# Summing four modulation quads on GpSimd before TensorE sees them

### What is the reference?

```python
for l in range(DEPTH):
    ctx_out = l < DEPTH - 1
    mod_l = jnp.split((jax.nn.silu(c) @ ada_w[l] + ada_b[l])[:, None, :], N_MOD, axis=-1)
    mod_c = jnp.split(jax.nn.silu(c_ctx) @ ada_w[l] + ada_b[l], N_MOD, axis=-1)
    pl = modulate(rms_norm(xl, norm1_g[l]), mod_l[0], mod_l[1]) @ w_in[l]
    pc = modulate(rms_norm(xc, norm1_g[l]), mod_c[0], mod_c[1]) @ w_in[l]
    ml, mc = token_mixing(pl, pc, ...)
    xl = xl + mod_l[2] * (ml @ w_out[l])
    hl = modulate(rms_norm(xl, norm2_g[l]), mod_l[3], mod_l[4])
    xl = xl + mod_l[5] * grouped_moe(hl, router_w, router_b, moe_w_gate[l], moe_w_up[l], moe_w_down[l])
    if ctx_out:
        ...
return rms_norm(xl, final_g)
```

### What does the change do?

Quads 8 to 11 are no longer multiplied with `c_pad` by TensorE. GpSimd scales each half of each load buffer by its column of `c` in place and adds the halves up from block to block (`weigh`), signalling `m_part` after each addition; TensorE then adds over the 128 partitions with four matmuls against ones (`add_up`). Quad 8 is summed in layer 0's input projection and handed over after input block 7. Quads 9 and 10 are handed over after blocks 5 and 7 of layer 1, and quad 11 between the router's matmuls before layer 1's second norm. Quad 7 stays on TensorE, is loaded between the output blocks, and is multiplied at the fourth attention job instead of the second. The load order changes with it, the blocks of quads 8 to 10 being spread between others; `gap_row` and `norm_row` go, and turns are counted by `turn_of`.

```diff
@@ -389,10 +387,15 @@
         OUT_SLOT = [0, 1, 2, 1]
-        AFTER_BLOCK = [{2: 2, 3: 3, 4: 4, 5: 5, 6: 6}, {}]
-        IN_ATTENTION = [7, 11]
-        IN_NORM, NORM_BANK = 8, 5
-        IN_GAP, GAP_BANK = [9, 10], [0, 6]
+        AFTER_BLOCK = [{2: 2, 3: 3, 4: 4, 5: 5, 6: 6, 7: 8}, {5: 9, 7: 10}]
+        IN_ATTENTION = [7, None]
+        IN_NORM, NORM_BANK = [None, 11], 5
+        WEIGHED = [8, 9, 10, 11]
+        TURNS = [0, 1, 2, 3, 4, 5, 6, 8, 7, 9, 10, 11]
+        QUAD_AT = 3
+        BEHIND = {8: [quad(4)[1], (0, N_ADA + 5), quad(5)[2], quad(6)[1]],
+                  9: [(1, N_ADA + 3), quad(9)[0], (1, N_ADA + 4), (1, N_ADA + 5)],
+                  10: [(1, N_ADA + 6), (1, N_ADA + 7), quad(10)[1], quad(10)[2]]}
         SPLIT_AFTER = [{1: (3,)}, {1: (3,), 2: (4,), 3: (5,), 4: (6,), 5: (7,)}]
@@ -402,16 +405,21 @@
                 order = order + [w_in_blocks[n]]
-                if l == 1 and n == 1:
-                    order = order + quad(IN_GAP[0]) + quad(IN_GAP[1])
-                if n in AFTER_BLOCK[l]:
+                if n in AFTER_BLOCK[l] and AFTER_BLOCK[l][n] not in WEIGHED:
                     order = order + quad(AFTER_BLOCK[l][n])
-            order = order + quad(IN_ATTENTION[l]) + w_out_blocks
-            ORDER.append(order if l else order + quad(IN_NORM))
-        def rows_buffer(q):
-            return norm_row if q == IN_NORM else gap_row if q in IN_GAP else mod_row
+            order = order + w_out_blocks[0:2] + quad(IN_NORM[l] or IN_ATTENTION[l]) + w_out_blocks[2:4]
+            for q in WEIGHED:
+                for g in range(4 if q in AFTER_BLOCK[l].values() else 0):
+                    order.insert(order.index(BEHIND[q][g]) + 1, quad(q)[g])
+            ORDER.append(order)
+        def turn_of(q):
+            return TURNS.index(q)
+        def weighed_before(q):
+            return (KC - 1) * WEIGHED.index(q)
@@ -621,8 +629,11 @@
                     bl, br = ORDER[l][p - RAW]
-                    if br < N_ADA:
-                        sp.wait_ge(ada_mm, bl * QUADS + br // 4 + 1)
+                    q = bl * QUADS + br // 4
+                    if br < N_ADA and q in WEIGHED and br % 4 < 3:
+                        sp.wait_ge(m_part, weighed_before(q) + 2 * (br % 4) + 2)
+                    elif br < N_ADA:
+                        sp.wait_ge(ada_mm, turn_of(q) + 1)
                     else:
@@ -678,11 +689,11 @@
                 for p in range(RAW, len(ORDER[l])):
+                    if l and p == RAW:
+                        sp.wait_ge(q_back[1], 16)
                     if p == ORDER[l].index((l, N_ADA + (4 if l else 3))):
...
                     free_slot(l, p)
-                    if l and ORDER[l][p] == (l, 4 * (IN_GAP[1] % QUADS)):
-                        sp.wait_ge(q_back[1], 16)
                     load_block(l, p)
@@ -821,11 +832,34 @@
+            def weigh(q):
+                halves = [slice(0, 512), slice(512, D)]
+                pool.wait_ge(s_xev, 5)
+                for k in range(KC):
+                    bl, r = quad(q)[k // 2]
+                    if k % 2 == 0:
+                        pool.wait_ge(*landed(raw_index(bl, r)))
+                    block = wide(raw_of(bl, r))
+                    for hs in halves:
+                        ins = pool.tensor_scalar(block[:, k % 2, hs], block[:, k % 2, hs], c_pad[:, k, 0:1], 1.0, ALU.mult, ALU.mult)
+                    then(ins)
+                    if k:
+                        if k > 1:
+                            pool.wait_ge(m_part, weighed_before(q) + k - 1)
+                        for hs in halves:
+                            ins = pool.tensor_tensor(block[:, 0, hs], block[:, k % 2, hs], sums[:, 0, hs], ALU.add)
+                        ins.then_inc(m_part, 1)
+                    sums = block
             pool.memset(c_pad[:, :, :], 0.0).then_inc(s_zero, 1)
...
+                for q in WEIGHED:
+                    if q in AFTER_BLOCK[l].values():
+                        weigh(q)
                 pool.wait_ge(used, done(l, N_ADA))
@@ -871,6 +905,8 @@
                 ins.then_inc(s_rw, 1)
+                if IN_NORM[l]:
+                    weigh(IN_NORM[l])
@@ -1422,12 +1458,20 @@
+            def add_up(q, dst):
+                bl, r = quad(q)[3]
+                pe.wait_ge(m_part, weighed_before(q) + KC - 1)
+                for g in range(4):
+                    ins = pe.matmul(dst[32 * g:32 * g + 32, 0:BW], ones[:, 0:32], wide(raw_of(bl, r))[:, 0, g * BW:(g + 1) * BW],
+                                    start=True, stop=True)
+                ins.then_inc(ada_mm, 1)
             def turn(q, dst):
-                pe.wait_ge(m_row, q + 1)
-                rows = rows_buffer(q)
+                pe.wait_ge(m_row, turn_of(q) + 1)
                 for c in range(2):
-                    ins = pe.transpose(dst[:, BW + c * P:BW + (c + 1) * P], rows[:, q % 2, c * P:(c + 1) * P], ident)
+                    ins = pe.transpose(dst[:, BW + c * P:BW + (c + 1) * P], mod_row[:, turn_of(q) % 2, c * P:(c + 1) * P], ident)
                 ins.then_inc(m_turn, 1)
@@ -1534,12 +1578,9 @@
-                    modulate(IN_GAP[0], bank[GAP_BANK[0]])
-                    turn(IN_GAP[0], bank[GAP_BANK[0]])
                     pe.wait_ge(q_ya, E * rounds_before(l))
...
                         combine(l - 1, u)
-                    modulate(IN_GAP[1], bank[GAP_BANK[1]])
                 norm(2 * l, T)
@@ -1667,9 +1704,12 @@
                         q = AFTER_BLOCK[l][n]
-                        if q > min(AFTER_BLOCK[l].values()):
-                            pe.wait_ge(s_mod, q)
-                        modulate(q, bank[7])
+                        if l or n > 2:
+                            pe.wait_ge(s_mod, turn_of(q))
+                        if q in WEIGHED:
+                            add_up(q, bank[7])
+                        else:
+                            modulate(q, bank[7])
                     after_block(n)
@@ -1751,14 +1791,14 @@
                         turn(AFTER_BLOCK[l][7], bank[7])
-                    if i == 1:
-                        pe.wait_ge(s_mod, IN_ATTENTION[l])
+                    if IN_ATTENTION[l] and i == QUAD_AT:
+                        pe.wait_ge(s_mod, turn_of(IN_ATTENTION[l]))
                         modulate(IN_ATTENTION[l], bank[7])
-                    if i == 2:
+                    if IN_ATTENTION[l] and i == QUAD_AT + 1:
                         turn(IN_ATTENTION[l], bank[7])
...
                         pe.wait_ge(s_pool, l + 1)
-                        pe.wait_ge(s_mod, IN_ATTENTION[l] + 1)
+                        pe.wait_ge(s_mod, turn_of(IN_ATTENTION[l] or AFTER_BLOCK[l][7]) + 1)
                         pe.wait_ge(t_ex, 2 * (j0 + n_jobs - 1))
@@ -1806,9 +1846,13 @@
                 router_strips(6)
+                if IN_NORM[l]:
+                    add_up(IN_NORM[l], bank[NORM_BANK])
                 pe.wait_ge(n_sqc, (l + 1) * KC)
...
                 router_strips(7).then_inc(r_lt, 1)
+                if IN_NORM[l]:
+                    turn(IN_NORM[l], bank[NORM_BANK])
@@ -1844,12 +1890,6 @@
                         positions()
-                    if l == 0 and k >= 3:
-                        if k == 3:
-                            pe.wait_ge(q_ta, 2)
-                        modulate_rows(IN_NORM, bank[NORM_BANK], k - 3)
-                if l == 0:
-                    modulate_rows(IN_NORM, bank[NORM_BANK], KC - 3)
@@ -1943,8 +1981,6 @@
                                     if k == 0:
-                                        modulate_rows(IN_NORM, bank[NORM_BANK], KC - 2)
-                                        modulate_rows(IN_NORM, bank[NORM_BANK], KC - 1)
                                         pe.wait_ge(x_hi, 1)
@@ -2129,15 +2163,15 @@
-                dve.wait_ge(ada_mm, q + 1)
-                if q >= 2:
-                    dve.wait_ge(m_turn, q - 1)
-                rows = rows_buffer(q)
-                dve.tensor_copy(rows[:, q % 2, :], src[:, 0:BW]).then_inc(m_row, 1)
+                n = turn_of(q)
+                dve.wait_ge(ada_mm, n + 1)
+                if n >= 2:
+                    dve.wait_ge(m_turn, n - 1)
+                dve.tensor_copy(mod_row[:, n % 2, :], src[:, 0:BW]).then_inc(m_row, 1)
...
-                dve.wait_ge(m_turn, q + 1)
+                dve.wait_ge(m_turn, turn_of(q) + 1)
                 l, v = q // QUADS, q % QUADS
@@ -2449,8 +2477,12 @@
                 add_gated(7, bank[7], 2, o_ev)
+                if IN_NORM[l]:
+                    take_rows(IN_NORM[l], bank[NORM_BANK])
                 dve.wait_ge(r_lt, l + 1)
                 dve.tensor_copy(logit_t[:, :], bank[1][:, 0:S]).then_inc(r_le, 1)
+                if IN_NORM[l]:
+                    take_modulation(IN_NORM[l], bank[NORM_BANK])
@@ -2597,9 +2629,6 @@
                             split_expert(l, k, 0, i, j + 1)
-                        if k == 0 and e == 0:
-                            take_rows(IN_NORM, bank[NORM_BANK])
```

(29 more changed lines are left out.)

### What did one profiled run look like?

The page is one execution under the profiler, slowest core; times in us unless marked ns, Lnnn a source line. Parts: engine busy times, 40 slices in busy tenths (PEclk is TensorE's granted clock), DMA queues, the critical chain, the costliest instruction groups (busy, mean ns, idle before and its releaser), DMA issues.

```text
span 835.3 us, 13077 instructions
## 1 busy us (share of the span) xinstructions
PE 759.7 (91%) x4866; PEld 598.5 (72%) x4866; DVE 522.8 (63%) x770; ACT 472.1 (57%) x666; POOL 196.0 (23%) x182
## 2 busy tenths in 40 slices
PE   4599899999999897999999769999999799999995
PEld 3278767856787556888888536998679588888884
DVE  2354423369632736888889556652684769988985
ACT  3354121278612635888888537631873567777763
POOL 0104000630004045799942160304103000000000
PEclk9899999999999697999999979999999699999998
DMA  9993787862211139999999899841524049999942
GB/s 360 379 255 128 274 321 269 308 213 81 68 50 51 51 128 410 376 382 354 349 367 354 308 365 265 280 153 51 191 100 147 34 151 356 343 358 343 363 151 78
DMA packets 88259, 199.75 MB, mean 239 GB/s; under 512 B 19366, under 2 KB 45520, under 8 KB 88188
## 3 DMA queue, kind: packets, MB, share of 16 engines
q1 hardware_dynamic: 82816, 189.36, 63.4%
q0 software_dynamic: 4464, 8.05, 2.6%
q10 hardware_dynamic: 908, 1.42, 0.5%
HBM read 195.48 MB, written 11.53 MB: 248 GB/s over the span
## 4 chain that ended last, share of the span: by engine, by line
PE 69%; POOL 8%; DVE 7%; ACT 6%; issue 5%; DMA 4%; SPq 0%; POOLq 0%; ACTq 0%; DVEq 0%
PE bank L1388 13%; PE bank L1390 13%; PE bank L1389 12%; PE bank L1415 4%; POOL onehot L891 4%; POOL x_row L901 2%; PE bank L1556 2%; PE bank L1703 2%; PE bank L1557 2%; PE bank L1558 2%; PE bank L1729 2%; PE bank L1715 2%; DVE w_lo L2417 2%; DMA raw<-in_w_in 2%; ACT w_hi L1243 1%
## 5 line engine op out<-in xcount | busy, mean ns | idle before, releaser
L2417 DVE TENSOR_TENSOR w_lo<-raw,w_hi 128x2048 fp32r<-128x2048 f32 x96 | 219.8, 2294 | 21.5 <-ACT w_hi L1243 20.8
L1243 ACT ACTIVATE w_hi<-raw 128x2048 fp32r<-128x2048 f32 x96 | 184.2, 1919 | 42.9 <-PE bank L1390 34.5
L1388 PE MATMUL bank<-h_hi,w_hi 128*128 128x512 f32 (+2 forms) x288 | 103.6, 360 | 8.6 <-DVE h_lo L2171 5.9
L1389 PE MATMUL bank<-h_lo,w_hi 128*128 128x512 f32 (+2 forms) x288 | 100.9, 350 | 0.0
L1390 PE MATMUL bank<-h_hi,w_lo 128*128 128x512 f32 (+2 forms) x288 | 100.9, 350 | 0.0
L1388 PE MATMUL bank<-w_hi,xg_hi 128*128 128x512 f32 x192 | 78.0, 406 | 0.5 <-DVE xg_lo L2656 0.5
L984 ACT ACTIVATE w_hi<-raw 128x2048 fp32r<-128x2048 f32 (+1 forms) x20 | 37.3, 1867 | 69.8 <-PE bank L1390 55.2
L1390 PE MATMUL bank<-w_hi,xg_lo 128*128 128x512 f32 x192 | 75.6, 394 | 0.0
L1389 PE MATMUL bank<-w_lo,xg_hi 128*128 128x512 f32 x192 | 75.4, 393 | 0.0
L2114 DVE TENSOR_TENSOR w_lo<-raw,w_hi 128x2048 fp32r<-128x2048 f32 (+1 forms) x20 | 45.0, 2251 | 46.6 <-ACT w_hi L984 46.4
L1388 PEld LDWEIGHTS bank<-h_hi,w_hi 128*128 128x128 f32 (+1 forms) x288 | 53.9, 187 | 18.4 <-issue 8.2
(11 more groups left out here) (335 smaller groups left out, 1542.0 us busy)
## 6 DMA issues: line engine op xcount, KB each, us to landing
raw<-in_ada_w SPq DMA_DIRECT2D x46, 1024.0 KB, 10.9
raw<-in_moe_w_gate SPq DMA_DIRECT2D x64, 512.0 KB, 5.4
raw<-in_moe_w_up SPq DMA_DIRECT2D x64, 512.0 KB, 6.3
raw<-in_moe_w_down SPq DMA_DIRECT2D x64, 512.0 KB
raw<-in_w_in SPq DMA_DIRECT2D x14, 1024.0 KB, 10.6
raw<-in_w_out SPq DMA_DIRECT2D x8, 1024.0 KB, 5.4
ada_first<-in_ada_w SPq DMA_DIRECT2D x2, 1024.0 KB, 19.5
h_rows<-h_full SPq DMA_DIRECT2D x2, 1024.0 KB, 4.2
```

Of the source, the lines that this page charges most:

```text
L1243: act.activation(w_hi[slot][:, :, :], raw[q][:, :, :], ACT.Copy).then_inc(split_hi, 1)
L1388: pe.matmul(dst, w_hi_, x_hi_, start=first, stop=False)
L1389: pe.matmul(dst, w_hi_, x_lo_, start=False, stop=False)
L2417: dve.tensor_tensor(w_lo[slot][:, :, :], raw[q][:, :, :], w_hi[slot][:, :, :].bitcast(F32), ALU.subtract).then_inc(split_lo, 1)
```

### How fast was the old version?

| | |
|---|---|
| median of 3 runs | 841.06 us (840.62 to 846.29) |
| the profiled execution: own time, span | 837.14 us, 835.3 us |
| busy: TensorE, VectorE, ScalarE, GpSimd | 759.7, 522.8, 472.1, 196.0 us |
| matmuls of the quads (L1415) | 736 of 32-column tiles from `raw`, 47.5 us busy |
| granted TensorE clock, 310 to 320, 320 to 330, 330 to 340 us | 0.82, 0.67, 1.00 |
| TensorE busy in 310 to 320 us | 2.60 us |
| layer 1: input projection begins, its last block ends, attention begins | 512.4, 583.7, 586.6 us |
| layer 1: additions of squares on GpSimd begin | 640.2 us |
| GpSimd scaling 128x512 by a column, mean of 2 | 958 ns |
| loads moved, of that `ada_w` | 199.75 MB, 48 blocks of 1 MB |

### What did the forecast say?

Bound where changed by TensorE or a load its order holds up. Layer 0's net gain of 10 to 11 us and layer 1's loss of about 1 gave about 9.5 off 841.1: 831.5 us, range 821 to 843.

### Did it help?

Run time went up by 4.2%.

The changed kernel takes 877.57 us (median; 875.68 to 878.53) against 840.84 us for the kernel before on the same chip: a ratio of 1.0418, 95% interval 1.0383 to 1.0454, slower by about 37 us. Its profiled execution took 875.68 us, its span is 873.9 us.

A forecast was written before the change was run, and what follows sets the result against it.

The forecast's parts named there:

- Layer 0's input projection would give back about 2 us for 4 MB more and buffers held for longer: Layer 0's input projection: 4 MB more loaded, in buffers GpSimd holds for longer, costs about 2 us.
- TensorE would wait about 7 us for quad 10 in layer 1, for a net loss of about 1 us: Layer 1's input projection: GpSimd ends quads 9 and 10 near 588, TensorE needs them about 580; layer nets about 1 us loss.
- Quad 11's weighing would fit the idle time of GpSimd before 640 us: Layer 1, before 640 us: weighing fits idle time; quad 11's row copy and transposes add 1.5 us, short matmuls 1.
- The experts of layer 0 would gain 10 us, and 3 more for quad 8's own matmuls: Layer 0's second norm and first experts: weights load during the norm, ending a wait and low clock, 10 us; matmuls 3.
- Quads 9, 10 and 11 would free 8.6 us of TensorE in layer 1: Layer 1's chain: quad 10 leaving TensorE frees 3.5 us, quad 11 3.59, quad 9 1.5 before the row sums.
- The strongest way to the other side: Layer 1: GpSimd starts no earlier than 529, 40 us a quad, giving 855 us; slower by over 1% had chance 0.15.

### Why was the prediction wrong?

I forecast 831.5 us, range 821 to 843, and 55% for faster by over 1%; it took 877.6. The main cause is stated first: GpSimd's arithmetic costs the whole difference. It stands between the landing of a load and what needs it next, the release of a load buffer in layer 0 and TensorE's next product in layer 1, and a smaller part of it slows VectorE. With its arithmetic left out for all four quads, and each load buffer given back when its own block has landed, the same kernel takes 841.95 us, as much as the kernel before timed beside it (842.95).

- *Layer 0's input projection would give back about 2 us for 4 MB more and buffers held for longer.* This is the step that failed worst. The kernel was 22.6 us late when layer 0's second norm began. (A quad is one modulation vector, summed from four blocks of weights of 1 MB.) A buffer of quad 8 is given back when the quad's next block has landed and its first half is scaled and added, some 4 us later; the next block itself stands behind loads that wait for such a buffer. Loads are issued in a fixed order, so input blocks 6 and 7 went out 21.6 and 20.0 us late. With quad 8's arithmetic left out and its buffers given back at their own landing, 12.7 of the 22.6 us go; with the release bound to the next block's landing, nearly as much (12.3); with the buffers given back at their own landing and the arithmetic done on another tile, again nearly as much (12.0). So the wait for the next block alone and GpSimd's work alone each cost under 1 us of this stretch. Together, as one chain of landing, arithmetic, release and next load, they took more than the queue had in hand. I had named the longer holding and given it no length, though the order of loads and the rate on GpSimd were both at hand. The 9.9 us of this stretch that remain without quad 8's arithmetic are only partly explained: input blocks 6 and 7 are still issued 5.9 and 5.8 us later than before the change, TensorE waits 2.6 and 2.2 us for them, and block 7's products begin 7.1 us later. The 4 MB more may be the reason; no run shows it.
- *TensorE would wait about 7 us for quad 10 in layer 1, for a net loss of about 1 us.* The mechanism was right, the size wrong (and by the forecast's own times, ready at 588 and needed at 580, the wait was 8): layer 1's part alone makes the kernel 16.5 us slower. GpSimd began quad 9 44.3 us after layer 0's last store of rows; in the kernel before, the small weights that come first were ready 50.4 us after it. So the start moved up by 6 us and not by the 12 that I had counted on. Quad 9 then took 39.5 us against the forecast 33 to 38, because additions beside a busy VectorE took 4.4 to 4.9 us a pair instead of 2.5. TensorE waited twice, 7.5 us for quad 9 (which I had taken to be in time) and 3.4 us for quad 10. Without the arithmetic of these two quads the stretch is 14.3 us shorter.
- *Quad 11's weighing would fit the idle time of GpSimd before 640 us.* It did fit GpSimd, but it ran beside layer 1's attention, whose VectorE work it slowed: 128x512 subtractions took 1579 instead of 682 ns. The attention took 39.2 us instead of 37.4, and 34.9 with no weighing at all, so by these differences the weighing cost about 4 us, where the forecast had put it at nothing. No run leaves out this quad's arithmetic alone.
- *The experts of layer 0 would gain 10 us, and 3 more for quad 8's own matmuls.* TensorE's 7.4 us wait did go, and from the first gather to the last store of rows the experts took 174.7 instead of 179.3 us, a gain of 4.6 (6.1 in another execution of the same layer 0). TensorE found other waits in its place, 2.2 and 1.6 us for gathered rows. The 3 us for the matmuls had the wrong sign: the norm ahead of the experts became 2.4 us longer (1.0 in that other execution), with the granted clock at 0.50 from 300 to 320 us.
- *Quads 9, 10 and 11 would free 8.6 us of TensorE in layer 1.* Even with GpSimd costing nothing the stretch gained 3.6 us. The matmuls of quads 9 and 10 had run while TensorE would otherwise have stood still: without them it stood still for 12.2 us ahead of the row sums, and the first input block ran at a clock of 0.51 (0.76 before) and took 19.9 us instead of 17.2. I counted pieces of the chain of waits as time to be saved, without asking what would bound that place next.
- *The strongest way to the other side* put layer 1's loss first (TensorE waiting 28 us or more, 855 us in all) and did not name layer 0's load queue. Layer 0 cost more than layer 1: with layer 1's part of the change alone the kernel takes 858.1 us, 16.5 over the kernel before, which leaves 19.5 us for layer 0.

### What carries over to other kernels?

When an engine is to work in the buffers of a load ring, write down for each buffer when it is given back and which load waits for it, hop by hop, and compare that with when the buffer is given back today; a release that depends on a later load through the same in-order queue is a chain of its own. Ask too what an engine that is given new work shares with the engines beside it: work put into GpSimd's idle time made VectorE slower. Short matmuls that fill TensorE's idle time were nearly free here, and the block behind them ran at a higher clock with them than without: before moving such matmuls away, ask whether TensorE would have been busy with something else. Leaving out the arithmetic of the engine that takes over the work is a quick measure of what a move could win at best; here it was nothing.

### What did the runs show of the hardware?

GpSimd's 128x512 scaling took 742 ns in the mean of 64, and its addition of two 128x512 tiles 1.25 us where VectorE was quiet and 2.2 to 2.45 us while VectorE split weights (a subtraction of two tiles in the same memory). The Trainium skill, GPSIMD Engine Reference, section 3.1 (Elementwise — side-by-side cycle accounting), gives about 2.6 cycles per element for such an addition, by which 512 elements at the 1.2 GHz of that page's section 1 (Specifications) would be 1.11 us, as an estimate; the quiet figure here is 13% above it. Section 1 of the same page of the Trainium skill says that GpSimd's memory interface is shared with VectorE and that an instruction of VectorE with two inputs in that memory contends with it; the trace agrees, with up to 4.9 against 2.5 us for a pair.

VectorE pays as well. In layer 1's attention, beside GpSimd's weighing of quad 11, its 128x512 subtractions took 1579 ns in the mean instead of 682, and its 128x512 scalings 817 instead of 487. Its 128x512 copies out of TensorE's banks were not slowed (676 and 686 ns).

TensorE's granted clock was 0.53 over 10 us without a matmul (483 to 493 us of the run in which GpSimd does none of the arithmetic), and 0.51 over 508 to 518 us of the same run, where it was busy for 6.5 of 10 us after a wait for the norm. The Trainium skill, TensorE: Matmul & The Clock Gate, Part 1, What's actually happening, gives the idle level as 1.2 GHz, half of full speed, and the trace agrees with 0.50 to 0.53.
